# TensorE's loop over 32 experts written out, and a tenth place for expert weights in the residual's memory

## The edit

TensorE's loop over groups of three experts becomes 31 pieces of code, one behind the other; an expert's own loop over its blocks stays. `xT` lies in a block of 4096 words for each partition. Once the residual is complete, it is written to DRAM (`x_kept`) and the block serves as the tenth weight place. Behind the last weight unit the residual is read back into the place of a unit that has been read, and VectorE's adds to it, one group of which stood inside the last block, all stand behind the blocks. SyncE's loop takes five experts a turn.

```diff
-FURTHER = 3
+FURTHER = 4
 PLACES = RING + FURTHER
-PERIOD = 3
+PERIOD = 5
...
-        xT = sb("xT", [P, KT, NT])
+        x_place = sb("x_place", [P, UNIT])
+        xT = x_place[:, 0:KT * NT].rearrange("p (k t) -> p k t", k=KT)
+        x_kept = nc.dram_tensor("x_kept", [P, KT * NT], F32, kind="Internal").ap()
...
-        place_slot = [order[0], None, None] + order[1:] + [None]
+        place_slot = [order[0], None, None] + order[1:] + [None, None]
...
-                places.append((region[:, at:at + UNIT], further_landed[i], 0))
+                words = region[:, at:at + UNIT] if i < FURTHER - 1 else x_place[:]
+                places.append((words, further_landed[i], 0))
...
-        last_units = RING * (NE - 2) + 3
+        last_units = RING * (NE - 2) + 2
...
+        x_words = places[(last_units + 1) % PLACES][0][:, 0:KT * NT]
+        x_end = x_words.rearrange("p (k t) -> p k t", k=KT)
...
-                return pe.value_load(ints[0:1, bass.ds(k + AT_BLOCKS, 1)], min_val=1, max_val=MAX_BLOCKS)
+                return pe.value_load(ints[0:1, AT_BLOCKS + k:AT_BLOCKS + k + 1], min_val=1, max_val=MAX_BLOCKS)
...
-            with pe.Fori(0, (NE - 2) // PERIOD) as p:
-                for c in range(PERIOD):
-                    expert(p * PERIOD + (c + 1), RING * (c + 1),
-                           lambda n: p * (16 * RING * PERIOD // PLACES) + landed_count(n))
-            expert(NE - 1, RING * (NE - 1), landed_count)
+            for k in range(1, NE):
+                expert(k, RING * k, landed_count)
...
-                if last:
-                    steps[0], steps[1] = 0, tail_step
-                    dve.wait_ge(added, 2 * b + 1)
-                    for c in range(4):
-                        add_prompt(0, acc_pairs[:, 0], c)
...
-            with dve.Fori(0, before_last) as p:
-                steady_block(p + 1, False)
-            steady_block(before_last + 1, True)
-            for r in range(2):
-                if r:
-                    for c in range(4):
-                        add_prompt(1, acc_pairs[:, 1], c)
-                add_samples(r, acc_pairs[:, r], r)
+            with dve.Fori(0, later) as p:
+                steady_block(p + 1)
+            steps[0], steps[1] = 0, tail_step
+            dve.wait_ge(x_back, 16)
+            dve.wait_ge(added, 2 * later + 1)
+            for c in range(4):
+                add_prompt(0, acc_pairs[:, 0], c)
+            add_samples(0, acc_pairs[:, 0], 0)
+            for c in range(4):
+                add_prompt(1, acc_pairs[:, 1], c)
...
-            add_samples(1, psum[:, B_GATE:B_GATE + GROUPS, 0:NT], 1)
+            add_samples(1, acc_pairs[:, 1], 1)
+            add_samples(1, psum[:, B_GATE:B_GATE + GROUPS, 0:NT], 0)
...
+                elif n == PLACES - 2:
+                    sp.wait_ge(x1_gained, KT)
+                    sp.dma_start(x_kept, x_place[:, 0:KT * NT]).then_inc(x_out, 16)
+                    sp.wait_ge(*full("h2", 2, 1))
                 elif n == PLACES - 1:
-                    sp.wait_ge(*full("h2", 2, 1))
+                    sp.wait_ge(x1_squared, KT)
+                    sp.wait_ge(x_out, 16)
...
                         if i < FURTHER:
-                            sp.wait_ge(unit_read[i + FURTHER], before)
+                            sp.wait_ge(unit_read[i + RING - FURTHER], before)
...
+            sp.wait_ge(unit_read[(last_units + 1) % RING], blocks_to(NE - 2))
+            sp.dma_start(x_words, x_kept).then_inc(x_back, 16)
...
-    nc = _bacc.Bacc("TRN2", target_bir_lowering=False, num_devices=1)
+    nc = _bacc.Bacc("TRN2", target_bir_lowering=False, num_devices=1, dynamic_dma_scratch_size=8192)
```

More of the change, by code:

```diff
@@ L72 @@
 AT_ORDER = AT_ROUND + N_LIST
-AT_EARLIER = AT_ORDER + NE
-N_INTS = AT_EARLIER + 1
+N_INTS = AT_ORDER + NE
 def const_pack():
@@ L279, in build @@
         mT = G.take(KT, NT)
-        OPEN = REGION + KT * NT - FURTHER * UNIT
+        OPEN = REGION + KT * NT - (FURTHER - 1) * UNIT
         HIGH = REGION + KT * NT - UNIT
@@ L392, in build @@
         rows_added = sem("rows_added")
+        x_out = sem("x_out")
+        x_back = sem("x_back")
         moe_in = sem("moe_in")
@@ L1368, in _ @@
                         for m in range(c + 1) if c == ready else (c,) if c > ready else ():
-                            last = pe.transpose(outs[j][0:n, P * m:P * m + P], xT[:, 2 * m + r, t0:t0 + n], ident)
+                            last = pe.transpose(outs[j][0:n, P * m:P * m + P], x_end[:, 2 * m + r, t0:t0 + n], ident)
                         if c == KT // 2 - 1:
@@ L2005, in _ @@
                                    None, ALU.add))
-            dve.tensor_scalar(ints[0:1, AT_EARLIER:AT_EARLIER + 1], bank("cum")[0:1, 2 * NE - 1:2 * NE], -2.0, None,
-                              ALU.add)
             dve.tensor_copy(ints[0:1, AT_ORDER:AT_ORDER + NE], bank("cum")[0:1, 2 * NE:3 * NE])
@@ L2070, in add_sums, with expert_block @@
                     .then_inc(added, 1)
-            def expert_block(b, next_column, this_expert, next_expert, this_round, first, last=False):
+            def expert_block(b, next_column, this_expert, next_expert, this_round, first):
                 dve.wait_ge(gathered, b + 1)
@@ L2111, in expert_block, with steady_block @@
                 turn_gathered(b + 1, False)
-            def steady_block(b, last):
+            def steady_block(b):
                 next_column = dve.value_load(ints[0:1, bass.ds(b + (AT_COLUMN + 1), 1)], min_val=0,
@@ L2120, in steady_block @@
                 expert_block(b, bass.ds(next_column, 1), bass.ds(this_expert, 1), bass.ds(next_expert, 1),
-                             bass.ds(this_round, 1), False, last)
+                             bass.ds(this_round, 1), False)
             gates = modT[:, 40:48, :].rearrange("p (c r) s -> p r c s", r=2)
-            x_pairs = xT[:].rearrange("p (c r) t -> p r c t", r=2)
+            x_pairs = x_end.rearrange("p (c r) t -> p r c t", r=2)
             def add_samples(r, src, part):
@@ L2145, in _ @@
             later = dve.value_load(ints[0:1, AT_LATER:AT_LATER + 1], min_val=NE - 1, max_val=MAX_BLOCKS - 1)
-            before_last = dve.value_load(ints[0:1, AT_EARLIER:AT_EARLIER + 1], min_val=NE - 2, max_val=MAX_BLOCKS - 2)
-            with dve.Fori(0, before_last) as p:
-                steady_block(p + 1, False)
-            steady_block(before_last + 1, True)
-            for r in range(2):
-                if r:
-                    for c in range(4):
-                        add_prompt(1, acc_pairs[:, 1], c)
-                add_samples(r, acc_pairs[:, r], r)
+            with dve.Fori(0, later) as p:
[8 more added lines that the diff above has]
+                add_prompt(1, acc_pairs[:, 1], c)
             dve.memset(fin_ss, 1.0).then_inc(fin_ss_set, 1)
```

## The computation

```python
x = x + gt1 * mixer(h)                     # the residual, [320, 1024]
h = rmsnorm(x, g_norm2) * (1 + sc2) + sh2
logits = h @ w_router + b_router
topv, topi = top_k(logits, 4)              # 4 of 32 experts for each token
w = softmax(topv)
for e in range(32):                        # on the tokens that chose e
    gu = h[tok] @ w_gu[e] + b_gu[e]        # w_gu[e]: 1024 x 2048
    gate, up = min(gu[:, :1024], 7), clip(gu[:, 1024:], -7, 7)
    act = (up + 1) * gate * sigmoid(1.702 * gate)
    moe[tok] += w * (act @ w_down[e] + b_down[e])   # w_down[e]: 1024 x 1024
y = rmsnorm(x + gt2 * moe, g_final)
```

## Baseline

| | before |
|---|---|
| median of 3 runs | 1477.24 us (1472.10 to 1478.53) |
| the profiled execution's own time | 1470.45 us |
| its span | 1468.8 us |
| TensorE busy (matmul) | 1310.3 us, 89% |
| VectorE busy | 668.9 us, 46% |
| moved by DMA | 506.39 MB, mean 345 GB/s |
| TensorE and DMA busy, 700 to 800 us | 89.10 us and 0.95 |
| TensorE and DMA busy, 1000 to 1100 us | 79.83 us and 1.01 |
| TensorE and DMA busy, 1300 to 1400 us | 98.09 us and 1.01 |
| TensorE's granted clock over the run | 0.967 of 2.4 GHz |

### Profiler output for the unedited kernel

One profiled execution on the slowest core, in us unless ns is written; L12 is line 12 of the kernel. 1 busy time (PEld: TensorE's weight loads), 2 busy tenths in 40 slices (PEclk: granted clock), 3 DMA queues, 4 the chain that ended last, 5 costly groups with the idle time before them and its releaser, 6 DMA issues.

```text
span 1468.8 us, 40388 instructions
## 1 busy us (share of the span) xinstructions
PE 1310.3 (89%) x16345; PEld 712.6 (49%) x16346; DVE 668.9 (46%) x1476; ACT 222.1 (15%) x487; POOL 67.9 (5%) x120
## 2 busy tenths in 40 slices
PE   5988979999999889989898987887978879999996
PEld 3455656466666544444444443433434334444543
DVE  2434557456642644444443443433423334445456
ACT  3135532311111110000000000000000000000002
POOL 2021410000011100000000000000000000000000
PEclk9999999999999899999999999999989999999999
DMA  9955992960294679898988999999999999999994
GB/s 320 353 180 179 371 401 99 372 204 1 65 363 191 258 296 429 343 428 357 429 357 378 386 428 429 428 429 428 429 429 429 428 429 429 429 428 428 428 428 175
DMA packets 66795, 506.39 MB, mean 345 GB/s; under 512 B 6720, under 2 KB 6984, under 8 KB 39892
## 3 DMA queue, kind: packets, MB, share of 16 engines
q1 hardware_dynamic: 59220, 482.82, 79.8%
q0 software_dynamic: 7520, 22.83, 4.8%
HBM read 500.52 MB, written 5.11 MB: 344 GB/s over the span
## 4 chain that ended last, share of the span: by engine, by line
PE 67%; DMA 24%; DVE 5%; issue 2%; ACT 1%; SPq 0%; POOL 0%; ACTq 0%; DVEq 0%
PE psum L635 63%; DMA region<-in_w_down 14%; DMA ring<-in_w_down 8%; PE psum L880 2%; DMA ring<-in_w_ada 1%; DVE rstd L1809 1%; DVE region L1414 1%; DVE small L1599 1%; PE psum L912 0%; DVE region L1559 0%; ACT ring L2515 0%; DVE small L1563 0%; DVE ring L1817 0%; ACT region L2316 0%; DVE region L1578 0%
## 5 line engine op out<-in xcount | busy, mean ns | idle before, releaser
L635 PE MATMUL psum<-ring,cT 128*32 128x256 f32 (+1 forms) x5440 | 344.7, 398 | 54.9 <-DMA ring<-in_w_gu 35.5
L635 PE MATMUL psum<-region 128*32 128x256 f32 (+9 forms) x3498 | 257.6, 395 | 25.1 <-DMA region<-in_w_down 20.6
L635 PEld LDWEIGHTS psum<-ring,cT 128*32 128x32 f32 x5440 | 172.4, 113 | 214.4 <-issue 72.0
L2069 DVE TENSOR_TENSOR region<-region,psum 128x1280 f32<-128x1280 f32 x108 | 160.7, 1488 | 250.2 <-PE psum L635 250.2
L635 PE MATMUL psum<-ring,region 128*32 128x256 f32 (+3 forms) x2656 | 201.6, 377 | 16.4 <-DMA ring<-in_w_down 13.9
L635 PEld LDWEIGHTS psum<-region 128*32 128x32 f32 (+6 forms) x3498 | 117.3, 114 | 144.0 <-issue 71.9
L635 PE MATMUL psum<-region,ring 128*128 128x320 f32 x576 | 164.2, 441 | 0.1
L635 PEld LDWEIGHTS psum<-ring,region 128*32 128x32 f32 (+2 forms) x2656 | 107.0, 118 | 97.2 <-issue 45.7
L635 PEld LDWEIGHTS psum<-region,ring 128*128 128x128 f32 x576 | 109.1, 193 | 49.3 <-issue 7.8
L635 PE MATMUL psum<-region,cT 128*32 128x256 f32 x1856 | 117.2, 395 | 11.6 <-DMA region<-in_w_gu 11.6
L2198 ACT ACTIVATE region<-psum 128x512 f32<-128x512 f32 (+9 forms) x175 | 78.9, 456 | 321.8 <-PE psum L635 231.2
(11 more groups left out here) (364 smaller groups left out, 835.1 us busy)
## 6 DMA issues: line engine op xcount, KB each, us to landing
ring<-in_w_gu SPq DMA_DIRECT2D x95, 2048.0 KB, 21.3
region<-in_w_gu SPq DMA_DIRECT2D x33, 2048.0 KB, 25.8
ring<-in_w_down SPq DMA_DIRECT2D x32, 2048.0 KB, 18.6
region<-in_w_down SPq DMA_DIRECT2D x32, 2048.0 KB, 18.3
ring<-in_w_in SPq DMA_DIRECT2D x9, 2048.0 KB, 17.0
ring<-in_cache_k SPq DMA_DIRECT2D x64, 256.0 KB, 4.9
ring<-in_cache_v POOLq DMA_DIRECT2D x64, 256.0 KB, 5.7
ring<-in_w_ada SPq DMA_DIRECT2D x8, 2048.0 KB, 13.4
```

Of the source, the lines that this page charges most:

```text
L635: return pe.matmul(out, lhsT, rhs, start=start, stop=stop, skip_group_check=True)
L2069: dve.tensor_tensor(acc_pairs[:, r], acc_pairs[:, r], psum[:, B_SUM:B_SUM + GROUPS, 0:NT], ALU.add)\
```

## Measured

New time over old: 0.9916, so faster.

| | before | after |
|---|---|---|
| median of 8 runs each | 1475.68 us (1470.44 to 1480.97) | 1464.49 us (1457.02 to 1467.77) |
| ratio | | 0.9916, 95% interval 0.9892 to 0.9941 |
| the profiled execution's own time, its span | 1470.45, 1468.8 us | 1465.49, 1463.5 us |
| first sign of the experts' code (an issue gap of 1.3 us at its first branch) | 517.53 us | 525.59 us |
| from there to the end of the span | 951.3 us | 937.9 us |

The change is worth 11.2 us by the medians, about 12.4 us by the ratio. The profiled pair shows only 5.3 us: 13.4 us gained from the first sign of the experts' code on, 8.1 us lost ahead of it.

The account below looks back on a forecast made before the run. The supply of expert weights was taken to bound everything up to about 1200 us. Place -15, residual +3, instruction fetching +2, tail +2 and seams -3 gave about -11 us: 1466 us, range 1450 to 1482.

Parts of the forecast that it names:

- a place is paid again at each crossing: Expert weight transfers before 816 us: TensorE and transfers alternate every 66.7 us; a tenth place takes up to 4.9 us off each crossing.
- The size of that term: Tenth weight place: at most 24 us for five dips, against 25 us of TensorE waits between 500 and 900 us; 15 taken.
- writing out saves 3 us of seams for 2 us of fetching: TensorE's expert loop: the outer loop's seam, 0.98 us ten times, goes, perhaps 3 us; about 1 MB more instructions cost 2 us.
- The strongest way to the other side: Experts' code on TensorE: first-met code, fetched while transfers are saturated, costs about 1 us in each of 31 experts, giving 1497 us.
- The tail and the store: VectorE's adds after the last block, 2 us; residual's 1.3 MB written and read back, 3 us each, with 3 us in the sum.

## Afterwards

### Why the prediction was right in its sum and off in its terms

The main cause of the measured gain is the tenth weight place, worth 26 us: with that place alone taken away, the changed kernel went from 1464.49 to 1490.94 us. The rest of the change takes more than half of it back. Kernels that lacked parts of the change measured each part, by their medians (ratios to the kernel before in brackets):

| part | kernels compared | predicted | measured |
|---|---|---|---|
| loop over experts written out | nine places, written out (1.0050), against before | -3 + 2 us | +7.4 us |
| residual written out and read back, adds moved | the same with these added (1.0097) | +3 + 2 us | +7 us |
| tenth place | the whole change (0.9916) against the kernel of the row above | -15 us | -26 us |
| sum | | -11 us | -12 us |

That the sum was met within 1 us is luck. The place was priced 11 us too low and its two companions together 10 us too low, and the two errors cancel.

**That a place is paid again at each crossing** was right. The forecast was that the chain goes from TensorE to a transfer and back about every 66 us, which is one crossing, and that one more place takes its time off each crossing and not once. Written out, crossings took 71.8 us with eight places (where SyncE's loop was written out too), 67.6 us with nine and 61.4 us with ten, and the kernels stepped by 29.5 and 26.4 us: many times the 4.9 us that one unit's transfer takes.

**The size of that term** was the step that failed. The forecast took one unit's transfer, 4.9 us at 429 GB/s, off each of five crossings, at most 24 us, and cut this to 15 us because TensorE had 25 us of waits to give up and would keep some. Two profiles that differ in the tenth place show 28.8 us over the five crossings: 4.9, 6.4, 6.4, 4.7 and 6.4 us. The waits did shrink much as forecast, from 26.1 to 9.6 us, which is 16.5 us. The other 12.3 us were put at nothing: the same matmuls kept TensorE busy for 291.2 us with nine places, at a granted clock of 0.96, and for 278.9 us with ten, at 1.00. In the written out kernel with nine places, 32 matmuls took 3.61 us behind a wait of 2.78 us, at a granted clock of 0.57, where they take 1.93 us at full clock. With nine places 16 of 26 waits of 2.1 to 3.0 us had such a slow start behind them, with ten none of five waits of 1.9 to 2.0 us. What decides between the 16 and the ten stays open. Of the 28.8 us the changed kernel gives 4.8 back behind these crossings.

**That writing out saves 3 us of seams for 2 us of fetching** was wrong in sign. The seam did fall, from 1.0 us and 0.5 us to 0.4 us, 2.6 us in all over the five crossings. But the loop over three experts had kept its code, 10 instruction packets between 480 and 1440 us, and the written out kernel with nine places fetched 64. I priced those at 2 us as so many more bytes. In the trace they go with landings of 27.2 to 27.5 us where crossings without an instruction packet took 25.3 to 25.9 us, and the one crossing of the kernel before that held three such packets took 27.23 us. Over the five crossings TensorE waited 5.6 us longer for transfers and was busy 5.0 us longer at the lower clock. By the medians writing out alone cost 7.4 us. That the fetches are the reason for all of it is argued from these landings, not isolated.

**The strongest way to the other side**, code met for the first time holding TensorE up by 1 us in each expert, did not occur: behind the first expert the seams are 0.4 us. What price there was showed in the weight transfers.

**What I had not asked: could the tenth place have been had with the loop?** With ten places and six units for each expert the pattern of places repeats after five experts, so the loop has to take five. That kernel ran at 1474.49 us, ratio 0.9993, with five stops of 7 us at its ways back. The kernel of before with six experts a turn and nothing else changed ran 24.8 us slower (1498.74 against 1473.92 us), with four such stops. The stops thus belong to the length of the loop and not to the tenth place. Writing out therefore costs 7.4 us beside a loop of three and saves 11 us beside a loop of five (0.9916 against 0.9993): in this change it is the condition for the place's gain, not a gain of its own.

**The tail and the store**, 2 + 3 us in the forecast, came to 7 us. The adds' move was seen. Writing the residual and reading it back were priced at 3 us each, but the sum held only one of the two, without a reason. The reading was not free: it stands behind the last weights on the same queue, and VectorE waits 3.0 us for it. The tail grew by 4.7 us between the two profiles.

**The profiled pair understates the gain.** The part ahead of the experts is 8.1 us longer after, in code that the change leaves as it is. TensorE's granted clock between 20 and 40 us was 0.92 before and 0.73 after, between 320 and 340 us 0.99 and 0.83. The other three written out kernels and the loop over six show the same low clock from 20 to 40 us (0.73 to 0.76), though three of these four have 1.00 from 320 to 340 us, and they start their experts 6 to 8 us later than before; the loop over five, at 0.89, starts 1.3 us later. With one profile of each this may be a property of these programs or chance; it stays open, and so does how much of the 7.4 us it makes up.

### What to carry to other kernels

When a chain goes back and forth between an engine and the transfers that feed it, count how often: a further buffer is paid at every crossing. Price the waits that it takes away and also the slow matmuls behind them: here these were 12.3 us of 28.8. A loop on TensorE whose body was kept between turns cost 1 us at its way back here; those too long to be kept cost 7 us there, so see in the queue view whether instruction packets go on arriving, and then either shorten the body or write it all out. Written out code has a price too: here the kernel took 7.4 us more, and its weights landed later.

### What the runs showed of the hardware

- A loop of 1452 TensorE matmuls and weight loads ran with 10 instruction packets in 960 us and 1 us at the way back; loops of 2420 and 2904 fetched 74 and 71 packets and stopped 6.7 to 7.6 us at each way back.
- Three instruction packets beside full weight queues went with a landing 1.3 to 2.2 us later, although they carry 0.05 MB beside some 11.6 MB.
- The cost of a wait can double by the clock: 32 matmuls took 3.61 and 3.19 us in place of 1.93 behind waits of 2.78 and 2.11 us. The length of the wait alone doesn't decide it: behind waits of 2.96 us in the kernel before they took 1.93, 1.93, 2.38 and 3.42 us, and behind one of 1.99 us in the changed kernel 1.93 us.
